# Value projection of the linear-attention prefix moved behind its sum, with squares summed on GpSimd

**Profiler page.** How to read it: one execution, slowest core, us unless ns; L and a number is a source line. 1 busy time by engine, 2 the same in 40 slices (tenths; PEclk the granted TensorE clock), 3 DMA queues, 4 the chain that set the end, 5 groups by cost and what they waited for, 6 DMA issues and landing times. The chain is left out here.

```text
span 771.4 us, 12536 instructions; the slowest of 8 cores (753.6 to 771.4 us)
## 1 busy us (share of the span) xinstructions
PE 676.8 (88%) x4868; PEld 616.1 (80%) x4868; DVE 458.5 (59%) x933; ACT 373.3 (48%) x663; POOL 43.6 (6%) x44
## 2 busy tenths in 40 slices
PE   2559899978998999999899998568789999999995
PEld 0149888866897888989788987457689999999995
DVE  0084538746376595867758576765676666544544
ACT  0255724324453656454465654855455555543341
POOL 0300110002020110202011000000000000000000
PEclk9978999997999999999999998857878888899998
DMA  8867514341411313131141300111546555566661
GB/s 252 267 203 216 175 46 125 105 67 50 149 55 48 133 56 114 51 137 55 36 156 56 113 1 0 28 28 55 139 96 167 161 163 164 164 177 182 187 176 73
DMA packets 32309, 89.27 MB, mean 116 GB/s; under 512 B 4251, under 2 KB 12156, under 8 KB 31996
## 3 DMA queue, kind: packets, MB, share of 16 engines
q1 hardware_dynamic: 32252, 88.48, 38.6%
HBM read 86.46 MB, written 2.01 MB: 115 GB/s over the span
## 5 line engine op out<-in xcount | busy, mean ns | idle before, releaser
L1060 DVE TENSOR_TENSOR wring_l<-raw,wring_h 128x1024 fp32r<-128x1024 f32 x85 | 104.0, 1224 | 94.6 <-ACT wring_h L755 93.8
L755 ACT ACTIVATE wring_h<-raw 128x1024 fp32r<-128x1024 f32 x85 | 90.1, 1062 | 119.7 <-PE bank L1392 119.0
L1390 PE MATMUL bank<-h_h,wring_h 128*128 128x264 f32 (+1 forms) x424 | 131.0, 309 | 5.8 <-DVE h_l L1018 3.2
L1391 PE MATMUL bank<-h_h,wring_l 128*128 128x264 f32 (+1 forms) x424 | 128.8, 304 | 0.0
L1392 PE MATMUL bank<-h_l,wring_h 128*128 128x264 f32 (+1 forms) x424 | 128.8, 304 | 0.0
L1390 PE MATMUL bank<-wres_h,wring_h 128*128 128x264 f32 (+2 forms) x352 | 104.2, 296 | 0.0
L1391 PE MATMUL bank<-wres_h,wring_l 128*128 128x264 f32 (+2 forms) x352 | 102.8, 292 | 0.0
L1392 PE MATMUL bank<-wres_l,wring_h 128*128 128x264 f32 (+2 forms) x352 | 102.7, 292 | 0.0
L1390 PEld LDWEIGHTS bank<-h_h,wring_h 128*128 128x128 f32 x424 | 90.5, 213 | 8.2 <-issue 6.7
L1391 PEld LDWEIGHTS bank<-h_h,wring_l 128*128 128x128 f32 x424 | 90.6, 214 | 0.1
L1392 PEld LDWEIGHTS bank<-h_l,wring_h 128*128 128x128 f32 x424 | 90.5, 213 | 0.0
(11 more groups left out here) (224 smaller groups left out, 1318.1 us busy)
## 6 DMA issues: line engine op xcount, KB each, us to landing
raw<-w_in SPq DMA_DIRECT2D x64, 512.0 KB, 3.9
raw<-w_ada_in SPq DMA_DIRECT2D x44, 512.0 KB, 4.7
raw<-w_strips_in SPq DMA_DIRECT2D x17, 512.0 KB, 4.5
xin<-x_pre_in SPq DMA_DIRECT2D x7, 1024.0 KB, 6.1
raw<-w_out_in SPq DMA_DIRECT2D x8, 512.0 KB, 3.8
raw<-w_z_in SPq DMA_DIRECT2D x4, 400.0 KB, 4.6
xin<-x_own_in SPq DMA_DIRECT2D x1, 1328.0 KB, 15.3
xin<-x_res_in SPq DMA_DIRECT2D x1, 1056.0 KB, 6.3
```

The source lines that it names most:

```text
L755: act.activation(unit_halves(step)[0], raw[slot][:, 0:n], ACT.Copy).then_inc(w_hi, 1)
L1060: dve.tensor_tensor(lo, raw[slot][:, 0:n], hi.bitcast(F32), ALU.subtract).then_inc(raw_used, 1)
L1390: pe.matmul(out, w[0], x[0], start=first, stop=False)
L1391: pe.matmul(out, w[1], x[0], start=False, stop=False)
```

**Old kernel.**

| Measure | Before |
|---|---|
| Time, median of 3 runs | 766.79 us (758.70 to 775.58) |
| Time of the profiled execution | 773.38 us |
| Span of its slowest core (core 3) | 771.4 us |
| TensorE busy | 676.8 us, 88% |
| VectorE busy | 458.5 us, 59% |
| ScalarE busy | 373.3 us, 48% |
| GpSimd busy | 43.6 us, 6% |
| DMA | 89.27 MB, mean 116 GB/s |

**Computes.**

```python
hn = rmsnorm(x, ln1_g) * (1.0 + sc1) + sh1      # 1024 wide, sc1 and sh1 from the condition c
z = hn @ w_in                                    # columns split among four head groups
...
k = ka; v = va; log_alpha = log_sigmoid(lra @ gla_wa2 + gla_ba) / 16
g = cumsum(log_alpha) within a chunk
u = einsum('bclhk,bclhv->bchkv', k * exp(g_end - g), v)
S = exp(g_end) * S_before + u                    # S of a head: 32 keys x 64 values
```

**Patch.** In six of the seven prefix blocks the va columns are no longer projected. The weighted keys, multiplied by each token's inverse norm, are instead multiplied by the block's raw token rows (x_tok, 1 MB a block, a new load), which gives 1024 columns, accumulated over the blocks in M with the decay; a column T collects the part that the shift sh1 multiplies. In the last block M is transposed, scaled and shifted, split in a high and a low part, and multiplied once by the va weights, which gives S. The vc columns take va's place in the 400-column projection (zc), so a block has six projections, put into slots 0, 1, 2, 4, 6 and 7 of eight. The squares of the blocks after the first are summed over all eight slices on GpSimd, and TensorE sums them over the partitions with one matmul in place of two. The last prefix block keeps the old form.

```diff
-PRE_MAIN = [("strip", "xb", 0), ("strip", "xb", 1), ("z1", 0), ("z1", 1), ("strip", "kc", 0), ("strip", "kc", 1), ("vc", 0), ("vc", 1)]
-LAST_MAIN = PRE_MAIN[0:2] + PRE_MAIN[4:8] + PRE_MAIN[2:4]
+PRE_MAIN = [("strip", "xb", 0), ("strip", "xb", 1), ("zc", 0), ("zc", 1), ("strip", "kc", 0), ("strip", "kc", 1)]
+LAST_MAIN = PRE_MAIN[0:2] + PRE_MAIN[4:6] + [("vc", 0), ("vc", 1), ("z1", 0), ("z1", 1)]
...
+PRE_SLOTS = [0, 1, 2, 4, 6, 7]
+NG = 8
...
+    at(12, ("rt", 0))
+    at(12, ("xtload", 0))
...
-        gla(g, b + 4, 1, wait=1)
+        at(b + 5, ("lrT", g))
+        at(b + 6, ("y", g))
+        at(b + 8, ("D", g), ("kd", g))
+        first, second = (b + 11, b + 13) if g + 1 < last else (b + 9, b + 10)
+        at(first, ("um", g, 0))
+        at(second, ("um", g, 1), ("ut", g))
+        if g + 1 < last:
+            at(b + 6, ("rt", g + 1))
+            at(second + 1, ("xtload", g + 1))
...
-        at(b + 2, ("ssq", g + 1, 0), ("sq", g + 1, 1), ("sqadd", g + 1, 1))
+        at(b + 2, ("sq", g + 1, 1), ("sqadd", g + 1, 1))
         at(b + 3, ("ssq", g + 1, 1))
...
+    at(b + 3, ("tb",), ("mt", 0), ("mt", 1), ("mw",))
+    at(b + 5, ("sf",))
...
+            def sqadd_whole(s, i, v):
+                acc = vA[:, 1, :]
+                link(pool.tensor_tensor(v[:, 0:2, :], v[:, 0:2, :], v[:, 2:4, :], ALU.add))
+                if i == 0:
+                    pool.wait_ge(full, filled(("u", "smp", 0)))
+                    if s > 1:
+                        pool.wait_ge(ss_part, ORDER["ssq", s - 1, 1] + 1)
+                    pool.tensor_tensor(acc, v[:, 0, :], v[:, 1, :], ALU.add).then_inc(sum_ok, 1)
+                    pool.wait_ge(sum_ok, ORDER["sqadd", s, i] + 1)
+                else:
+                    link(pool.tensor_tensor(acc, acc, v[:, 0, :], ALU.add))
+                    pool.tensor_tensor(acc, acc, v[:, 1, :], ALU.add).then_inc(sum_ok, 1)
...
+            def zc(s, i):
+                b = full_bank(("zc", s, i))
+                if i == 0:
+                    act.wait_ge(kd_ok, GLA_NO[s])
+                    piece_free(act, s)
+                act.activation(kl[:, i, :], b[:, 0:P + RANK], ACT.Copy)
+                done(act.activation(vbuf[PIECE_NO[s] % 2][:, i, :], b[:, P + RANK:P + RANK + GW], ACT.Copy))
+            def mw():
+                act.wait_ge(w_T, 1)
+                act.activation(wring[0][:, 0:D_MODEL], xt[:, 0, :], ACT.Copy).then_inc(shi_ok, 1)
...
+                    for i in range(TPB):
+                        e = ed[:, i * P:(i + 1) * P]
+                        ins = stt(e, kl[:, i, 0:P], rtok[:, s % 2, 0, i:i + 1], e, ALU.mult, ALU.mult)
+                    ins.then_inc(kd_ok, 1)
...
+            def rt_(s):
+                b = full_bank(("rt", s))
+                r = rtok[:, s % 2, :, :]
+                dve.tensor_copy(r[:, 0, :], b[:, 0:TPB])
+                chain.link(dve.reciprocal(r[:, 1, :], b[:, 0:TPB]))
+                done(dve.tensor_scalar(r[:, 1, :], r[:, 1, :], col(R_REAL, s), None, ALU.mult))
+            def um(s, c):
+                b, m = full_bank(("um", s, c)), M[:, 512 * c:512 * (c + 1)]
+                if c == 0:
+                    read_out(dve, ("D", s))
+                if s == 0:
+                    done(dve.tensor_copy(m, b[:, :]))
+                else:
+                    done(stt(m, m, dec[:, 0, 0:1], b[:, :], ALU.mult, ALU.add))
+            def ut(s):
+                b = full_bank(("ut", s))
+                if s == 0:
+                    done(dve.tensor_copy(T[:, :], b[:, 0:1]))
+                else:
+                    done(stt(T[:, :], T[:, :], dec[:, 0, 0:1], b[:, 0:1], ALU.mult, ALU.add))
+                read_out(dve, ("ut", s))
+                dve.sem_inc(s_ok, 1)
+            def tb():
+                dve.wait_ge(full, filled(("ut", NPRE - 2)))
+                dve.tensor_scalar(xt[:, 1, 0:P], ident, T[:, :], None, ALU.mult).then_inc(diag_ok, 1)
+                b = full_bank(("tb",))
+                done(dve.tensor_copy(xt[:, 1, P:2 * P], b[:, 0:P]))
+                read_out(dve, ("tb",))
+            def mt(c):
+                b = full_bank(("mt", c))
+                for i in range(4):
+                    k = 4 * c + i
+                    w = xt[:, 0, P * k:P * (k + 1)]
+                    chain.link(dve.tensor_scalar(w, xt[:, 1, P:2 * P], modT[:, 0, M_SH1 + k:M_SH1 + k + 1], None, ALU.mult))
+                    ins = stt(w, b[:, P * i:P * (i + 1)], gs1[:, 0, k:k + 1], w, ALU.mult, ALU.add)
+                done(ins)
+            def mw():
+                read_out(dve, ("mt", 1))
+                dve.sem_inc(w_T, 1)
+                dve.wait_ge(shi_ok, 1)
+                dve.tensor_tensor(wring[1][:, 0:D_MODEL], xt[:, 0, :], wring[0][:, 0:D_MODEL].bitcast(F32), ALU.subtract).then_inc(slo_ok, 1)
...
-                    t = (la, ed)[j][:, 0:n] if s in range(NPRE) else xcv[:, j, 0:n]
+                    t = vA[:, 0, 0:n] if s in range(NPRE - 1) else (la, ed)[j][:, 0:n] if s == NPRE - 1 else xcv[:, j, 0:n]
                     chain.link(dve.tensor_tensor(t, rg_a[:, j, 0:n], rg_a[:, j, 0:n], ALU.mult))
                     ins = stt(rg_v[:, j, 0:n], t, 1.0, rg_v[:, j, 0:n], ALU.add, ALU.mult)
+                    if j == 0 and s in range(NPRE - 1):
+                        chain.link(ins)
...
-                if i == 0:
+                whole = s in range(1, NPRE)
+                if i == 0 or whole:
                     wait(pe, rms_ok, BLOCK_NO[s])
-                pe.wait_ge(sum_ok, ORDER["ssq", s, i] + 1)
+                pe.wait_ge(sum_ok, ORDER["sqadd", s, i] + 1)
                 pe.wait_ge(cst_in, 32)
+                if whole:
+                    pe.matmul(sum_bank[:, 0:BLK], ones, vA[:, 1, :], start=True, stop=True).then_inc(ss_part, 1)
+                    return
...
+                    pe.matmul(b[:, 0:P], cst[:, K_TRI:K_TRI + P], la[:, 0:P], start=True, stop=False)
+                    pe.matmul(b[:, 0:P], ones, la[:, P:2 * P], start=False, stop=True)
+                    pe.matmul(b[:, P:2 * P], cst[:, K_TRI:K_TRI + P], la[:, P:2 * P], start=True, stop=True)
+                    for i in range(TPB):
+                        ins = pe.matmul(b[:, 2 * P:2 * P + 1], la[:, i * P:(i + 1) * P], halves[:, 0:1], start=(i == 0), stop=(i == TPB - 1))
+                    filled_by(ins)
...
+            def rt_(s):
+                b = free_bank(("rt", s))
+                pe.wait_ge(rms_ok, BLOCK_NO[s] + 1)
+                for i in range(TPB):
+                    ins = pe.matmul(b[:, i:i + 1], rms[0:1, i * P:(i + 1) * P], ones[0:1, 0:1], start=True, stop=True)
+                filled_by(ins)
+            def um(s, c):
+                b = free_bank(("um", s, c))
+                pe.wait_ge(kd_ok, GLA_NO[s] + 1)
+                pe.wait_ge(xt_in, 16 * (s + 1))
+                for i in range(TPB):
+                    ins = pe.matmul(b[:, :], ed[:, i * P:(i + 1) * P], xt[:, i, 512 * c:512 * (c + 1)], start=(i == 0), stop=(i == TPB - 1))
+                filled_by(ins)
+            def ut(s):
+                b = free_bank(("ut", s))
+                read_out(pe, ("rt", s))
+                for i in range(TPB):
+                    ins = pe.matmul(b[:, 0:1], ed[:, i * P:(i + 1) * P], rtok[:, s % 2, 1, i:i + 1], start=(i == 0), stop=(i == TPB - 1))
+                filled_by(ins)
+            def tb():
+                b = free_bank(("tb",))
+                pe.wait_ge(diag_ok, 1)
+                filled_by(pe.matmul(b[:, 0:P], ones, xt[:, 1, 0:P], start=True, stop=True))
+            def mt(c):
+                b = free_bank(("mt", c))
+                read_out(pe, ("ut", NPRE - 2))
+                for i in range(4):
+                    k = 4 * c + i
+                    ins = pe.transpose(b[:, P * i:P * (i + 1)], M[:, P * k:P * (k + 1)], ident)
+                filled_by(ins)
+            def sf():
+                b = free_bank(("sf",))
+                pe.wait_ge(slo_ok, 1)
+                w, x = [t[:, 0:D_MODEL] for t in wring], token_weights("va")
+                for k in range(KT):
+                    ins = thirds(b[:, 0:GW], [t[:, P * k:P * (k + 1)] for t in w], [t[:, k, :] for t in x], k == 0, k == KT - 1)
                 filled_by(ins)
```

More of the change, by code:

```diff
@@ L117 @@
 NMOD = 6
-NG = len(PRE_MAIN)
+PRE_SLOTS = [0, 1, 2, 4, 6, 7]
+NG = 8
 def schedule():
@@ L181, in schedule @@
     for g in range(NPRE):
-        for i, m in enumerate(PRE_MAIN if g < last else LAST_MAIN):
+        for i, m in zip(PRE_SLOTS, PRE_MAIN) if g < last else enumerate(LAST_MAIN):
             mains[NO + NG * g + i] = m + (g,) if m[0] == "strip" else (m[0], g, m[1])
@@ L236, in schedule @@
             at(slot + 1, ("modt", m), *{4: [("modfin", 1)], 5: [("modfin", 2)]}.get(m, []))
-    b, end = NO + NG * last, NO + NG * NPRE
+    b = NO + NG * last
+    end = b + len(LAST_MAIN)
+    at(b + 3, ("tb",), ("mt", 0), ("mt", 1), ("mw",))
+    at(b + 5, ("sf",))
     at(b + 1, ("xres",))
@@ L292 @@
 assert len(set(PLAN)) == len(PLAN)
```

(91 more changed lines are left out.)

**Effect.** New time over old: 1.036, so slower.

The changed kernel takes 793.51 us (median of four runs, 790.05 to 794.60) against 766.15 us before (758.70 to 775.58). The ratio is 1.036, with a 95% interval of 1.031 to 1.041: slower. The profiled execution took 793.05 us, with a span of 791.0 us on its slowest core (785.4 us as the median of the eight cores, 763.4 us before).

What follows compares the result with a forecast made beforehand. TensorE was taken to bound the prefix blocks (busy 49.22 of 50 us). 17 us saved, less 3 for the value product, 8 of waits and 4 for VectorE steps, left about 2 us gained: 765 us, range 749 to 781.

Steps and rivals of the forecast that it cites:

- TensorE sets the time in the prefix blocks, and 2.8 us of its work go from each.: Prefix blocks: TensorE busy 49.22 of 50 us, so work taken off it counts; 2.8 us a block, 17 us over six.
- The 0.9 us in it for small products: Prefix blocks: small products for the norm, the shift and the decay add perhaps 0.9 us of TensorE work a block.
- A wait of 1.3 us a block in the slot without a projection.: Prefix blocks, two slots without a projection: TensorE waits 1.3 us a block, 8 us in all.
- the chain from scores to transposes as at most 4 us: Prefix attention units: chain through ScalarE and VectorE takes at most 4 us; slot 3 has about 1.5 us to cover it.
- Nothing for the clock.: Prefix blocks: TensorE's granted clock was given as 1.00 before the change; the sum has no term for a lower clock.
- 7 us for the conversion in the last block (3 us for the value product, 4 us for the steps on VectorE).: Last block: the single value product costs 3 us, the sixteen linked VectorE steps on M with the split 4 us.
- The way to the other side: the open slots expose the chain, 4 us a block, with 10 us at the end, about 787 us.: Both open slots expose the whole chain, 24 us in all, plus 10 at the end; slower had chance 0.17.

**Why the prediction was wrong.**

The main cause of the slowdown is the order, not the work: with the value tiles gone, two slots of each prefix block had no projection, and in one of them TensorE waits 3.0 to 3.5 us for the attention chain (scores, sigmoids and scans, transposes) and then runs part of its work at the lower clock. With the same six projections moved into slots 0 to 5 and nothing else changed, the five blocks took 220.2 us instead of 244.2, and the whole kernel 770.63 us, level with the kernel before in the runs beside it (770.55 us; ratio 1.0015). The second cause is the conversion of the accumulated matrix M into the state in the last block: with it left out, and the state zero, the last block took 93.5 us instead of 104.9. With both edits the kernel took 754.37 us, by the ratio 1.2% below the kernel before.

Point by point:

- *TensorE sets the time in the prefix blocks, and 2.8 us of its work go from each.* Right. With the projections moved, TensorE's busy time over five blocks is 208.29 us at a clock of 0.99, against 221.64 us at 0.99 before: 2.7 us a block. The 0.9 us in it for small products had no row behind it; the total came out all the same.
- *A wait of 1.3 us a block in the slot without a projection.* This step failed. The prediction took the chain from scores to transposes as at most 4 us, saw 1.5 us of work to cover it, and then counted 1.3 of the 2.5 us that remain, for which it had no row. In one block of the trace after (core 3) the chain took 4.6 us (266.29 to 270.86), the cover was one product of 1.08 us, and the wait 3.46 us. About 0.9 us of the chain comes from a small VectorE copy that took 1.05 us beside an addition on GpSimd; in the unit from which the 4 us were read that copy took 0.17 us (324.56 in the trace before). Over five blocks TensorE's idle time rose by 14.0 us (from 229.40 - 221.64 = 7.8 to 243.00 - 221.19 = 21.8), 2.8 us a block.
- *Nothing for the clock.* This term was missing. The granted clock over five prefix blocks was 0.94 in the changed kernel and 0.99 both before and with the projections moved; the same instructions took 221.19 us of busy time in the one and 208.29 us in the other, 12.9 us or 2.6 us a block. The added waits were paid nearly twice. Wait and clock together, 5.4 us a block, outweigh the 2.7 us saved; 2.7 us a block is what core 3 lost (243.00 - 229.40 = 13.60 us).
- *7 us for the conversion in the last block (3 us for the value product, 4 us for the steps on VectorE).* Too small, 11.4 us, and the wait lay elsewhere. TensorE waited 5.7 us ahead of the steps, because VectorE, held by its order, came to the first one only 8.1 us after its input was ready (464.12 to 472.21). The sixteen steps themselves (474.4 to 479.1) ran while TensorE had other work, and its next wait, 4.8 us from 483.7 on, is there without the conversion too (4.2 us). The small products took 2.2 us at a clock of 0.50, and the value product 4.5 us at 0.59 instead of 3. The last block lost 15.5 us in all. The 4.1 us beyond the conversion are work and not waits: with the conversion left out, TensorE was busy there for 70.85 us instead of 66.27 before, and stood still for 22.9 us instead of 23.1 (core 3). The four float32 products of the sixth block, 3.8 us busy, are most of it; they fall into this stage, while the tiles that they replace lay in the one before.
- *The way to the other side: the open slots expose the chain, 4 us a block, with 10 us at the end, about 787 us.* The direction and the place were right: 793.51 us, with 11.4 us at the end. That the size is near is in part luck, as the 4 us stood for waits in both slots. The added waits were 2.8 us a block, of the 21.8 us over five blocks 16.6 were for the chain, nearly all in one of the two slots, and the clock, which this path did not have, added 2.6 us. The prediction named it and gave slower by over 2% a chance of 0.17.

**What to carry to other kernels.**

When work is taken off an engine that goes through a fixed order, look at what that work was hiding: list the dependent chains that begin before it and end behind it, with the length of each from the trace, and count as a new wait all of the chain that the remaining work does not cover. A hole that comes back in every block can cost more than its length, as here, where the clock fell with it (12.9 us beside 14.0 us of added waits); close it by spreading the work that is left over the slots that have chains to cover, and leave the empty slots where nothing is waited for. For a long serial conversion between two engines, two things are worth trying, and no run here did: other work of both queues between its steps, or a place in the slower engine's order ahead of what is not urgent.

**What the runs showed of the hardware.**

**A fall of the clock can lie wholly behind the wait.** In three of the five waits of 3.0 to 3.5 us for the attention chain (changed kernel, core 3), the granted clock was 1.00 as long as TensorE waited. In one of them it was still 0.89 in the first 1.40 us after the wait, where the engine was busy throughout, and 0.53 in the 3.30 us of full work that followed. In the other two the clock fell before the wait was over; in one of these it was 0.76 from 219.3 to 222.2 us, and 0.50 in the 5.4 us behind the wait. Whoever looks only at the clock of the wait itself can miss what it cost.

**The length of a wait alone did not decide it.** With the projections in slots 0 to 5, a wait of 2.73 us was followed by a clock of 0.50 (231.7 to 235.1 us), and one of 2.98 us by 1.00 throughout the next 6.9 us (363.1 to 370.0 us).

**A small copy took six times as long beside GpSimd.** Of VectorE's 20 copies of 128x2 elements in the five blocks, ten took 0.17 us and ten 1.04 to 1.08 us, in the changed kernel and in the one before (core 3). Each long one began during an addition on GpSimd and ended 0.02 to 0.03 us after it; no short one overlapped one. No run moved these additions, so what it would bring to part the two is open.
